# Squares of x in pairs, context states among the backward steps, output weights scaled together

## The edit

Squares of x are issued in pairs, at other places of the loop, and VectorE's scalings of x move with them. The forward states of context chunks 0 and 1 become steps of the backward loop, with a buffer `hctx` of their own. The last backward state (chunk 2), which nothing reads, is dropped. The scores and first exponents of chunk 2 are issued before the last backward state, and the copy of the last backward state to bf16 goes behind the first exponentials. All six scalings of `wout` stand together after the last weights, and the square of the first output tile is issued before the square of chunk 17.

```diff
@@ -246,6 +246,7 @@
 
         hx32 = Arena(arena, off_hcT, base=off_r1).alloc([16, 512], F32)
         hF = [hx32[:, 0:12, 384 + 64 * t:448 + 64 * t] for t in range(2)]
+        hctx = Arena(arena, off_xbcX, base=off_hcT).alloc([768], F32)
         hF_bf = Arena(arena, off_tri + 1536, base=off_tri).alloc([768], BF16)
         yn = scB.rearrange("p a b -> p (a b)")[:, 0:768]
         t2 = Arena(arena, off_xbcX, base=off_hcT).alloc([768], F32)
@@ -424,6 +425,7 @@
         yf_at = dft_mid_at + 5
         xtok_at = {n: k for k, n in enumerate([n for n in range(items.index((15, 0)), len(items)) if n not in late][:NCH])}
         order_b = [1, 0] + list(range(17, 1, -1))
+        steps = [(1, 1), (0, 1), (17, 1), (0, 0), (16, 1), (1, 0)] + [(cc, 1) for cc in range(15, 2, -1)]
         EX, SC, Y0, Y1, ST0 = (0, 1), (2, 3), 4, 5, 6
 
         def hinB(i):
@@ -513,15 +515,12 @@
                                op=ALU.mult).then_inc(*xwv.inc(cc, d))
 
 
-        uses = [(cc, 1, n % 2) for n, cc in enumerate(order_b)] + [(cc, 0, cc % 2) for cc in range(NCH)]
+        uses = [(cc, d, n % 2) for n, (cc, d) in enumerate(steps)] + [(cc, 0, (cc + 1) % 2) for cc in range(2, NCH)]
         prev_xw = {u[:2]: uses[n - 2][:2] for n, u in enumerate(uses) if n >= 2}
 
         def pool_hmul(pool, cc):
-            if cc > 0:
-                pool.wait_ge(*hst.at(cc - 1, 0, 1))
-            else:
-                pool.wait_ge(*h0.at("fwd"))
-            pool.tensor_tensor(out=heads(tmpS), in0=hF[(cc - 1) % 2], in1=bc_last(eaend[:, cc, 0:12], 64),
+            pool.wait_ge(*(hst.at(cc - 1, 0, 1) if cc > 2 else hst.at(3, 1, 1)))
+            pool.tensor_tensor(out=heads(tmpS), in0=heads(hctx) if cc == 2 else hF[(cc - 1) % 2], in1=bc_last(eaend[:, cc, 0:12], 64),
                                op=ALU.mult).then_inc(*hmul_p.inc(cc))
 
         def pool_rstdy(pool, cc):
@@ -543,17 +542,10 @@
             pool.wait_ge(*xtok_a.at(order_b[0]))
             pool_xw(pool, order_b[0], 1, 0)
             proj_over(pool)
-            for n, cc in enumerate(order_b):
+            for n, (cc, d) in enumerate(steps):
                 if n > 0:
-                    pool_xw(pool, cc, 1, n % 2)
-            for cc in (0, 1):
-                pool_xw(pool, cc, 0, cc % 2)
-                if cc == 0:
-                    pool.wait_ge(*zmm.at(0, 1))
-                    pool.memset(hF[1], 0.0).then_inc(*h0.inc("fwd"))
-                    pool.wait_ge(*hst.at(2, 1, 1))
-                pool_hmul(pool, cc)
-            pool_xw(pool, 2, 0, 0)
+                    pool_xw(pool, cc, d, n % 2)
+            pool_xw(pool, 2, 0, 1)
             for cc in range(2, NCH):
                 if cc == 14:
                     pool.wait_ge(*ymm.at(12, 3))
@@ -561,7 +553,7 @@
                 if cc + 1 < NCH:
                     pool_hmul(pool, cc)
                     if cc + 2 < NCH:
-                        pool_xw(pool, cc + 1, 0, (cc + 1) % 2)
+                        pool_xw(pool, cc + 1, 0, cc % 2)
                 if cc >= 4:
                     pool_rstdy(pool, cc - 2)
                 pool.wait_ge(*off_v.at(cc, 1, 1))
@@ -1003,21 +995,24 @@
         def pe_bwd(pe):
             pe_btok(pe, 0)
             pe_btok(pe, 1)
-            for n, cc in enumerate(order_b):
+            k = 0
+            for n, (cc, d) in enumerate(steps):
                 pe.wait_ge(*btk.at(cc))
                 if n >= 2:
-                    pe.wait_ge(*hst.at(order_b[n - 2], 1, 1))
-                pe_state(pe, cc, 1, n % 2, ST0 if n % 2 == 0 else Y0)
-                if n + 2 < NCH:
-                    pe_btok(pe, n + 2)
-                if n < 15:
-                    pe_z(pe, 14 - n)
-            pe.wait_ge(*zev.at(0, 1))
-            for cc in (0, 1):
-                pe_dense(pe, SC[1], 9 if cc == 0 else 5)
-                pe.wait_ge(*(hst.at(2, 1, 1) if cc == 0 else hst.at(0, 0, 1)))
-                pe_state(pe, cc, 0, cc % 2, ST0)
-            pe_dense(pe, SC[1], 8)
+                    pe.wait_ge(*hst.at(*steps[n - 2], 1))
+                if cc == 3:
+                    pe.wait_ge(*zev.at(0, 1))
+                    pe_scores(pe, 2)
+                    pe.wait_ge(*lr_ld.at("l", 3, 1))
+                    pe.wait_ge(*btk.at(2))
+                    pe_expo(pe, 2, 0)
+                pe_state(pe, cc, d, n % 2, ST0 if n % 2 == 0 else Y0)
+                if d == 1:
+                    if k + 2 < NCH:
+                        pe_btok(pe, k + 2)
+                    if k < 15:
+                        pe_z(pe, 14 - k)
+                    k += 1
 
         def pe_expo(pe, cc, g):
 
@@ -1052,6 +1047,8 @@
             hsrc = hF_bf if d == 0 else hinB(cc - 2)
             for half in range(2):
                 if d == 1:
+                    if cc == 2:
+                        pe.wait_ge(*hin.at(2, 1))
                     pe.wait_ge(*off_v.at(cc, 0, half))
                 for q in range(2):
                     g = 2 * half + q
@@ -1066,7 +1063,7 @@
                 for q in range(2):
                     g = 2 * half + q
                     ins = pe.matmul(PB(ST0 + half)[:, q * 192:(q + 1) * 192], lhsT=B_tok[:, cc, g * 128:(g + 1) * 128],
-                                    rhs=xw[cc % 2][:, g * 192:(g + 1) * 192], start=True, stop=True)
+                                    rhs=xw[(cc + 1) % 2][:, g * 192:(g + 1) * 192], start=True, stop=True)
             ins.then_inc(*stp.inc(cc, 0))
 
         def pe_y(pe, cc, g):
@@ -1095,10 +1092,8 @@
 
         def pe_scan(pe):
             pe_bwd(pe)
-            pe.wait_ge(*lr_ld.at("l", 3, 1))
-            pe_scores(pe, 2)
-            pe_expo(pe, 2, 0)
             pe_dense(pe, SC[1], 8)
+            pe.wait_ge(*hst.at(3, 1, 1))
             pe_off(pe, 2, 0)
             for cc in range(2, NCH):
                 pe_expo(pe, cc, 1)
@@ -1322,7 +1317,8 @@
                 act_square(act, i)
             act_hx(act, 0)
             act_hx(act, 1)
-            for i in range(6, 10):
+            squares = {-1: (6, 7), 0: (8, 9), 2: (10, 11), 4: (12, 13), 5: (14, 15), 7: (16, 17)}
+            for i in squares[-1]:
                 act_square(act, i)
             for n in range(len(items)):
                 if n < 15:
@@ -1341,10 +1337,8 @@
                     act_xtok(act, xtok_at[n - 1])
                 if n in (2, 5, 8):
                     act_hx(act, n // 3 + 2)
-                if n in (2, 5):
-                    t0, nt = groups[n // 3 + 3]
-                    for i in range(t0, t0 + nt):
-                        act_square(act, i)
+                for i in squares.get(n, ()):
+                    act_square(act, i)
             for outs_ in conv_outs[len(items):]:
                 for m in outs_:
                     act_item(act, m)
@@ -1415,22 +1409,27 @@
             if cc > 2:
                 act.wait_ge(*off_ps.at(cc - 1, 0, 1))
             act.wait_ge(*hst.at(cc - 1, 0, 1))
-            act.activation(out=heads(hF_bf), in_=hF[(cc - 1) % 2], func=AF.Identity).then_inc(*hin.inc(cc, 0))
+            act.activation(out=heads(hF_bf), in_=heads(hctx) if cc == 2 else hF[(cc - 1) % 2], func=AF.Identity).then_inc(*hin.inc(cc, 0))
+
+        def act_hinB(act, k):
+            cc = order_b[k]
+            act.wait_ge(*hst.at(order_b[k - 1], 1, 1))
+            act.activation(out=hinB(cc - 2), in_=hB[(k - 1) % 2], func=AF.Identity).then_inc(*hin.inc(cc, 1))
 
         def act_scan(act):
             act_z(act, 15)
             act_btok(act, 0)
             act_btok(act, 1)
-            for n, cc in enumerate(order_b):
-                if n + 2 < NCH:
-                    act_btok(act, n + 2)
+            for k, cc in enumerate(order_b[:-1]):
+                if k + 2 < NCH:
+                    act_btok(act, k + 2)
                 if cc >= 2:
-                    act.wait_ge(*hst.at(order_b[n - 1], 1, 1))
-                    act.activation(out=hinB(cc - 2), in_=hB[(n - 1) % 2], func=AF.Identity).then_inc(*hin.inc(cc, 1))
-                if n < 15:
-                    act_z(act, 14 - n)
+                    act_hinB(act, k)
+                if k < 15:
+                    act_z(act, 14 - k)
             act_hin(act, 2)
             act_expo(act, 2, 0)
+            act_hinB(act, 17)
             for cc in range(2, NCH):
                 act_expo(act, cc, 1)
                 if cc >= 4:
@@ -1447,6 +1446,7 @@
                     act_ysq(act, cc - 1)
             act_yn(act, NCH - 2)
             act_ynT(act, NCH - 2)
+            act_mix_s1(act, 0)
             act_ysq(act, NCH - 1)
 
         def act_mix_s1(act, i):
@@ -1472,7 +1472,8 @@
         def act_mix(act):
             act_yn(act, 17)
             for i in range(16):
-                act_mix_s1(act, i)
+                if i > 0:
+                    act_mix_s1(act, i)
                 if i == 1:
                     act_ynT(act, 17)
                 if i > 0:
@@ -1663,9 +1664,10 @@
                 if n in (3, 6, 9):
                     g = n // 3 + 1
```

(42 more changed lines are left out.)

## What the kernel has to compute

```python
def step(h, inp):                       # one chunk of 128 tokens
    s_c, a_c = inp
    return jnp.exp(a_c)[..., None, None] * h + s_c, h
...
y_c, hf_c, hb_c = ssd_bidir(xs_c, B_c, C_c, dt_c, dt_bias[l], a_log[l], h0, h0, keep_ctx)
y_x, _, _ = ssd_bidir(xs_x, B_x, C_x, dt_x, dt_bias[l], a_log[l], hf_c, hb_c, True)
x = x + gm_x * rms_norm(mixer_output(uf_x, z_x, xs_x, y_x, d_skip[l], g_ssd[l], w_out[l]), g_post_mix[l])
hx2 = modulate(rms_norm(x, g_pre_ffn[l]), sf_x, cf_x)
x = x + gf_x * rms_norm(swiglu(hx2, w_gate[l], w_up[l], w_down[l]), g_post_ffn[l])
```

## The kernel as it stood

| | |
|---|---|
| median of 3 runs | 1057.64 us (1057.63 to 1058.61) |
| profiled execution | 1058.14 us, span of its slowest core 1056.5 us |
| spans of the cores | 1047.5 to 1056.5 us |
| TensorE matmul busy | 941.2 us, 89% |
| VectorE, ScalarE, GpSimd busy | 505.0, 399.2, 321.1 us |
| the chain that ended last | PE 70%, issue 8%, DVE 7%, DMA 5%, ACT 5%, POOL 4% |

### Profiler output for the unedited kernel

How to read it: one execution, slowest core, us unless ns; L and a number is a source line. 1 busy time by engine, 2 the same in 40 slices (tenths; PEclk the granted TensorE clock), 3 DMA queues, 4 the chain that set the end, 5 groups by cost and what they waited for, 6 DMA issues and landing times.

```text
span 1056.5 us, 18199 instructions; the slowest of 8 cores (1047.5 to 1056.5 us)
## 1 busy us (share of the span) xinstructions
PE 941.2 (89%) x5893; PEld 479.2 (45%) x5893; DVE 505.0 (48%) x855; ACT 399.2 (38%) x762; POOL 321.1 (30%) x419
## 2 busy tenths in 40 slices
PE   1278999999999887777988899999989999999997
PEld 1244555455456455544444444444434444444443
DVE  2634266388976679999578321121020632111043
ACT  3164243255557467878576411111020211111021
POOL 4021110011124668896566211120212311230111
PEclk9998999999999899999899999999999999999999
DMA  9942569599510000023633665544448785886502
GB/s 253 298 123 73 81 66 139 140 120 120 72 57 10 2 3 3 3 41 83 122 114 105 80 80 73 72 64 72 70 60 102 158 149 73 110 109 99 70 40 120
DMA packets 100385, 95.93 MB, mean 91 GB/s; under 512 B 21672, under 2 KB 88680, under 8 KB 99144
## 3 DMA queue, kind: packets, MB, share of 16 engines
q0 software_dynamic: 87120, 51.44, 38.7%
q1 hardware_dynamic: 13176, 43.33, 12.8%
HBM read 137.40 MB, written 8.78 MB: 138 GB/s over the span
## 4 chain that ended last, share of the span: by engine, by line
PE 70%; issue 8%; DVE 7%; DMA 5%; ACT 5%; POOL 4%; DVEq 0%; ACTq 0%; POOLq 0%; SPq 0%
PE ps L1186 13%; PE ps L1193 13%; PE ps L1232 10%; PE ps L823 10%; PE ps L850 6%; PE ps L977 4%; PE ps L1248 4%; DMA arena<-w_ada 3%; DVE arena L1841 2%; DMA arena<-w_up 1%; PE ps L910 1%; ACT arena L1396 1%; ACT arena L1469 1%; DVE arena L1783 1%; POOL arena L524 1%
## 5 line engine op out<-in xcount | busy, mean ns | idle before, releaser
L1186 PE MATMUL ps<-arena 128*128 128x512 bf16 x704 | 167.7, 381 | 1.0 <-DVE arena L1876 1.0
L1897 DVE TENSOR_TENSOR arena<-arena,ps 128x512 bf16<-128x512 bf16 x88 | 60.5, 688 | 225.4 <-PE ps L1193 225.4
L1193 PE MATMUL ps<-arena 128*128 128x512 bf16 x704 | 166.6, 380 | 0.6 <-DMA arena<-w_up 0.6
L1499 ACT ACTIVATE arena<-ps 128x512 bf16<-128x512 f32 x88 | 52.6, 597 | 241.3 <-PE ps L1186 241.3
L1232 PE MATMUL ps<-arena 128*128 128x512 bf16 x528 | 117.7, 383 | 4.1 <-DVE arena L1913 3.1
L823 PE MATMUL ps<-arena 128*128 128x512 bf16 x512 | 121.1, 382 | 0.2 <-DVE arena L1633 0.2
L1193 PEld LDWEIGHTS ps<-arena 128*128 128x128 bf16 x704 | 69.0, 98 | 84.4 <-issue 2.1
L1186 PEld LDWEIGHTS ps<-arena 128*128 128x128 bf16 x704 | 68.9, 98 | 84.3 <-issue 2.8
L1232 PEld LDWEIGHTS ps<-arena 128*128 128x128 bf16 x528 | 52.0, 99 | 69.5 <-issue 9.9
L1618 DVE SCALAR_TENSOR_TENSOR arena<-arena 128x512 f32<-128x512 bf16 x102 | 78.4, 769 | 10.7
L607 POOL DMA_DIRECT2D arena<-w_gate x22 | 20.1, 914 | 198.4 <-PE ps L1193 186.2
(11 more groups left out here) (195 smaller groups left out, 1463.8 us busy)
## 6 DMA issues: line engine op xcount, KB each, us to landing
arena<-x SPq DMA_DIRECT2D x32, 512.0 KB, 4.4
arena<-w_gate POOLq DMA_DIRECT2D x22, 512.0 KB, 6.8
arena<-w_up POOLq DMA_DIRECT2D x22, 512.0 KB, 8.6
arena<-w_down POOLq DMA_DIRECT2D x44, 256.0 KB, 4.5
arena<-w_ada SPq DMA_DIRECT2D x8, 1024.0 KB, 15.8
arena<-w_ada POOLq DMA_DIRECT2D x8, 1024.0 KB, 12.1
out<-arena SPq DMA_DIRECT2D x16, 512.0 KB, 2.6
arena<-w_in POOLq DMA_DIRECT2D x16, 256.0 KB, 7.6
```

Source lines behind the costliest of these rows:

```text
L1186: ins = pe.matmul(PB(gb), lhsT=wgs[n % 2][:, k, fi * 128:(fi + 1) * 128], rhs=h2T[:, k, tok0:tok0 + 512], start=(k == 0), stop=(k == 7))
L1193: ins = pe.matmul(PB(ub), lhsT=wus[n % 2][:, k, fi * 128:(fi + 1) * 128], rhs=h2T[:, k, tok0:tok0 + 512], start=(k == 0), stop=(k == 7))
L1499: act.activation(out=sg[tg], in_=PB(0 if tg == 0 else 2), func=AF.Silu).then_inc(*sgl.inc(hh, fc, tg))
L1897: dve.tensor_tensor(out=hT[:, fc, tg * 512:(tg + 1) * 512], in0=sg[tg], in1=PB(1 if tg == 0 else 3), op=ALU.mult).then_inc(*hid.inc(hh, fc ...
```

## Timing with the edit

The kernel now needs 1.0% less time.

The changed kernel takes 1046.72 us (median of 4 runs, 1045.79 to 1047.61) against 1057.64 us; the ratio is 0.9896, 95% interval 0.9879 to 0.9913. The profiled execution took 1045.79 us. The kernel before took 1056.94 to 1058.61 us in its four runs. The forecast was 1036 us in a range of 1031 to 1042: the sign held, the size was twice what came. The gain is 1.0%; to a change of less than 2% either way, which is what came, the prediction had given a chance of 0.02. The experiments ran on a second chip, where the kernel before was timed again; two of the four executions with the squares alone, and one of the seven of the kernel before there, had one die at a lower clock and are left out.

A forecast was written before the change was run, and what follows sets the result against it. Three places were each paced by a different wait, with later stages bound by TensorE and keeping the gain. Terms of -10 (front), -11 (scan's turn) and -0.5 (scan's end) took 1057.6 by 21.5 to 1036 us, range 1031 to 1042.

The forecast's parts named there:

- the front: Projection stage before the scan: squares in pairs and scalings behind the copies remove two TensorE gaps and slow matmuls; -10 us.
- The scan's turn: From the end of the backward steps to the first forward weights: 12 us earlier, less 1 us for moved states; -11 us.
- The two context states in the backward loop: Backward loop: two small matmul groups and some 3.2 us on VectorE, which has slack in each step; +1 us.
- From the last addition to the first weights: End of the turn: chunk 3's state ready at 360.0, table load before it, weights start near 361.2 us.
- The baseline of the turn: Before the change, first weights start at 373.21 us, behind two serial context states, copy, offset matmul and table load.
- Scaling the output weights together: Scan's end: last weights freed some 3 us earlier, but projection waits for ScalarE's copy, starting only about 0.5 us earlier.
- the unlikely way to 1060 us: Rival: backward steps stall 1 us each, squares give back the front, chunk 17's square delays output projection 3 us; slower 0.02.

## Review

### Why the prediction was wrong

The main cause of the measured outcome: the gain of 10.9 us is for the most part that of the projection stage (the front), which got 10.5 us shorter. With only the squares and scalings of x moved, the kernel took 1046.99 and 1048.24 us, 9.1 us less than the kernel before on that chip; the whole change took 1046.72 us, 10.9 less than before on its own chip. The scan's turn, from the first gate-projection matmul to the first weights of the forward pass, got 6.0 us shorter where 11 were forecast. And two stages behind it grew that were given nothing in the sum, the start of the forward pass by 1.5 us and the output projection by 2.8.

- **Front, said to give 10 us: right in size.** TensorE's idle times of 3.44 us and the slow matmuls behind them went; the stage is 10.5 us shorter (303.63 to 293.12 us, median of the cores), and the later stages of the kernel with this part alone were as before. The prediction put the idle time down to VectorE's copy. The row names ScalarE's write of a convolved tile (L1316), which stood behind the same four squares: on the profiled core the copy ended at 74.00 us and ScalarE's write at 74.05. Pairing the squares moves both, so no run tells them apart.
- **The two context states in the backward loop, said to cost 1 us because VectorE has slack in each step: this is the step that failed.** They cost about 5.2 us. The last backward addition came 3.7 us later, counted from the first gate-projection matmul (58.4 us for 54.7). Of this 1.6 us was on TensorE: the loop's gate projections took 52.8 us for 51.2, for the two added groups and for waits on GpSimd, which had four products in a row. The other 2.0 us was VectorE's lag, and 1.5 us more went at the start of the forward pass. The slack, 0.82 us in each step of 3.15, was real only while VectorE was early. Its decay product then overlapped the end of GpSimd's product and took 1.20 us; once VectorE was late, it began beside GpSimd's and took 1.71 us on average, so the lag was never made up. With GpSimd's products for twelve chunks cut to one head of twelve, VectorE's product took 0.96 us and it caught up: the last backward addition came only 1.0 us later than before the change, the price that had been forecast, the first weights 2.6 us earlier than as changed, and the forward pass started at the old pace (4.63 us to the second weights, for 6.12): 4.1 us in all. That the lag begins at the two states is read from the traces; no run had them moved alone.
- **From the last addition to the first weights, said to take 1.2 us:** it took 1.6 us, 0.4 more.
- **The baseline of the turn.** I measured it on the slowest core, where it took 69.0 us before; three cores had such a turn and the median was 67.0. On the slowest core the fillers in front of the first exponents ran at a granted clock of 0.50 (365 to 368 us). Nearly 2 of the 12 us that I counted were there only on those cores.
- **Scaling the output weights together, said to give 0.5 us.** The last weights came early, but the projection went on waiting for ScalarE's copy, as forecast. The stage that holds this, the whole forward pass behind its start, is 0.3 us shorter; no run had this part alone, and single cores differ by more (123.7 to 124.7 us as changed).
- **The square of chunk 17 behind that of the first output tile, for which the sum had no term: wrong.** GpSimd waits for this square, and the loads of three weight tiles and the root of the first output tile stand behind that wait in its queue. The first residual came 11.6 us after the projection's start for 8.8 before, the next tile of x was loaded later, and the stage took 2.8 us longer. With the order of the two squares put back, the residual came at 8.5 us, the stage took 72.3 us for 76.4, and the kernel 1039.11 us. The prediction had named this cost, at 3 us, as part of the unlikely way to 1060 us, and it is what happened.

Set against a forecast of -21.5 us, the misses are 4.2 (states), 0.4 (way to the first weights), 1.9 (baseline) and 2.8 (square): 9.3 us, which leaves -12.2 where the stages add to -12.5 and the spans show -11.5. Why the order of the squares gave back 1.3 us more than the stage had lost was not tried.

### What to carry to other kernels

Slack read from a loop holds only in the phase in which it was read: before counting on it, ask what the instruction will run beside once it is late, above all VectorE beside GpSimd. When an instruction is moved back, follow every queue that waits for it, also one in which the waiting work itself is not urgent but loads and other roots stand behind the wait. And take a stage's length from all cores, as a short stretch at the low clock on the slowest one is easily booked as a gain.

### What the runs showed of the hardware

- VectorE's product of 768 fp32 elements took 0.96 us alone, 1.20 us when it began 0.38 us before the end of a GpSimd product, and 1.78 us when it began 0.97 us before that end (GpSimd from 321.42 for 1.47 us, VectorE from 321.92). The delay is nearly the whole rest of GpSimd's instruction. The Trainium skill, page "SBUF — State Buffer", section "SBUF: two separate sides", says that VectorE with two SBUF inputs and GpSimd take a shared pair of ports in turns, "for the whole instruction", so that the later one stands still. The trace agrees to within 0.15 us.
- GpSimd's products waited in the same way. Of the four in a row (7.19 us from 307.17) the first and third took 1.47 us, as alone; the second and fourth began 0.85 us before the end of a VectorE product and took 2.18 us.
- VectorE's scaling of a 128x1024 bf16 tile took 0.47 us alone, and 1.39 and 1.85 us when it began 1.1 and 1.6 us before the end of a GpSimd product. The cost of an instruction read from a trace can be the wait for the neighbour.
- A TensorE idle time of 2.25 us, with shorter ones around it (0.68 us busy in 3), was followed by a granted clock of 0.61 over the next 3 us, with 1.5 us lost at the start of the forward pass (median of the cores). With the same idle times one core of eight in that kernel, and three of eight in the kernel with the squares' order put back, kept the full clock. Where TensorE had not idled so, in the run with GpSimd's product cut, the granted clock stayed at 1.00 on all cores. The Trainium skill, page "TensorE: Matmul & The Clock Gate", section "What's actually happening", says that the clock depends on how busy the engine has been recently and has two levels. The trace shows both.
